# A decoder block's mixture of experts: a home on chip for every matrix of a team, and an earlier second team

## What was changed

The fourth down matrix of a team gets a home of its own in two halves: `d3_home` lies over tables that only attention and retention read, `d3_tail` lies in the work area. The first team's loads are ordered anew, some as quarters between the chunks of the projections. In the first pass the gather, its eviction and the gate matmuls go by pairs of steps, and a pair's quarter of the gate slots is loaded again as soon as it is read. Which team is second is read from `first_team`, made from the count of tokens for each expert; the loads read the table `order` from the third pass on. In the later passes all ups are released by `up_done` and all downs by `down_done[1]`, and the scatter stands ahead of the gates as a whole. Left out of the diff are declarations of semaphores and of small tiles.

```diff
 MASKED = -1e30
-D3_PIECES = ((0, 2), (2, 3), (3, 4))
...
-        slope = sb("slope", [P, 2])
         decay = sb("decay", [P, RET_HEADS, T])
         age = sb("age", [P, T])
+        d3_home = nc.alloc_sbuf_tensor_at("d3_home", [P, 2 * D], F32, offset=d3_at)
+        slope = sb("slope", [P, 2])
...
-        hidT = take(FT * P).rearrange("p (f s) -> p f s", f=FT)
-        take = carve([D + KT * T])
-        yS = take(D)
-        take = carve([2 * D + FF])
         onehot = take(TT * P).rearrange("p (a s) -> p a s", a=TT)
         gated = take(TT * P).rearrange("p (a s) -> p a s", a=TT)
+        d3_tail = take(2 * D)
+        take = carve([0])
+        hidT = take(FT * P).rearrange("p (f s) -> p f s", f=FT)
+        take = carve([KT * P])
...
@@ -350,9 +357,8 @@
                                                          spare[:, :]]
         MERGED = ((0, 1), (1, 2), (2, 4), (4, 6), (6, 8))
-        G_AT, U_AT, D_AT = (3, 4, 5, 10), (7, 0, 1, 2), (8, 9, 6, 0)
-        D_LAST = (8, 9, 6, 3)
+        G_AT, U_AT, D_AT = (3, 4, 5, 10), (7, 0, 1, 2), (8, 9, 6)
         def final_pass(eng):
...
@@ -385,8 +391,9 @@
                         sp.wait_ge(lo_ready, CH * Q + s + 1 - CH)
                     for m in range(2):
                         sp.dma_start(*piece(s, m)).then_inc(raw_loaded[s], 16)
-                    if behind is not None:
-                        quarter(behind[0], behind[1][:, bass.ds(s * 1024, 1024)], s)
+                    if fill is not None and fill[2][s] is not None:
+                        i = fill[2][s]
+                        quarter(fill[0], fill[1][:, bass.ds(i * 1024, 1024)], i)
             def columns_of(view, n_parts, width, i):
...
             sp.sem_inc(gate_loaded, 64)
+            def first_home(f):
+                row = slice(f * D, (f + 1) * D)
+                sp.dma_start(d3_home[:, row], wd_v[3][:, row]).then_inc(early, 16)
             def expert(view, p, j):
                 e = TEAM * p + j
@@ -441,49 +453,55 @@
             load_quad(Q_GATE, columns_of(gates_v, 2, 256, 0))
             sp.wait_ge(chunk_used, CH * Q_GATE)
+            sp.wait_ge(rat_ev, RET_HEADS)
+            first_home(0)
             quarter(U_AT[3], wu_v[3][:, bass.ds(0, 1024)], 0)
             with sp.Fori(1, GI) as i:
                 load_quad(Q_GATE + i, columns_of(gates_v, 2, 256, i), after_use=True)
                 quarter(U_AT[3], wu_v[3][:, bass.ds(i * 1024, 1024)], i)
-            sp.sem_inc(up_loaded, 16)
+            first_home(1)
             load_quad(Q_ATTN, full_rows(wattn_v, 0), after_use=True)
-            for m, (Q, view, c) in enumerate(((Q_WRET, wret_v, 0), (Q_WRET + 1, wret_v, CH),
-                                              (Q_OUT, wout_v, 0), (Q_OUT + 1, wout_v, CH))):
-                load_quad(Q, full_rows(view, c), after_use=True, behind=(D_AT[2], wd_v[2]) if m == 3 else None)
-                quarter(D_AT[1], wd_v[1][:, bass.ds(m * 1024, 1024)], m)
-            sp.sem_inc(down012_loaded, 32)
-            def load_last_down(p, done):
-                for m, (f, end) in enumerate(D3_PIECES):
-                    sp.wait_ge(up_done if m else up_half, done)
-                    words = slice(f * D, end * D)
-                    sp.dma_start(slots[D_AT[3]][:, words], expert(wd_v, p, 3)[:, words]).then_inc(down3_loaded[m], 16)
+            load_quad(Q_WRET, full_rows(wret_v, 0), after_use=True, fill=(D_AT[1], wd_v[1], (0, None, 1, None)))
+            quarter(D_AT[0], wd_v[0][:, bass.ds(2048, 1024)], 2)
+            load_quad(Q_WRET + 1, full_rows(wret_v, CH), after_use=True, fill=(D_AT[1], wd_v[1], (2, None, 3, None)))
+            quarter(D_AT[0], wd_v[0][:, bass.ds(3072, 1024)], 3)
+            sp.wait_ge(bA_ev, KT // 2)
+            load_quad(Q_OUT, full_rows(wout_v, 0), after_use=True, fill=(U_AT[0], wu_v[0], (None, 0, None, 1)))
+            load_quad(Q_OUT + 1, full_rows(wout_v, CH), after_use=True, fill=(D_AT[2], wd_v[2], (0, 1, 2, 3)))
+            sp.sem_inc(down_loaded, 48)
+            def load_tail(p):
+                sp.dma_start(d3_tail, expert(wd_v, p, 3)[:, 2 * D:4 * D]).then_inc(down_loaded, 16)
+            def load_ups_downs(p, done):
+                sp.wait_ge(up_done, done)
+                load_whole(p, wu_v, U_AT, range(TEAM), up_loaded)
+                sp.wait_ge(down_done[1], done)
+                load_whole(p, wd_v, D_AT, (0, 1, 2), down_loaded)
+                sp.dma_start(d3_home[:, :], expert(wd_v, p, 3)[:, 0:2 * D]).then_inc(down_loaded, 16)
+                load_tail(p)
             sp.wait_ge(b_ready, len(MERGED))
-            load_whole(0, wu_v, U_AT, (0,), up_loaded)
-            sp.wait_ge(chunk_used, CH * QUADS)
-            load_whole(0, wu_v, U_AT, (1, 2), up_loaded)
+            sp.dma_start(slots[U_AT[0]][:, 2048:4096], wu_v[0][:, 2048:4096]).then_inc(up_loaded, 16)
+            for s in range(CH):
+                sp.wait_ge(chunk_used, CH * (Q_OUT + 1) + s + 1)
+                words = slice(s * RAW, (s + 1) * RAW)
+                for j in (1, 2):
+                    sp.dma_start(slots[U_AT[j]][:, words], wu_v[j][:, words]).then_inc(up_loaded, 16)
             sp.wait_ge(x2_ev, 2 * TT)
-            load_whole(0, wd_v, D_AT, (0,), down012_loaded)
-            def refill(p, q, n, first=False):
-                if first:
-                    for h, done in enumerate((gate_half, gate_done)):
-                        sp.wait_ge(done, 1)
-                        for j in range(TEAM):
-                            words = slice(h * 2048, (h + 1) * 2048)
-                            sp.dma_start(slots[G_AT[j]][:, words], expert(wg_v, q, j)[:, words]).then_inc(gate_loaded, 16)
-                else:
-                    sp.wait_ge(gate_done, n + 1)
-                    load_whole(q, wg_v, G_AT, range(TEAM), gate_loaded)
-                load_last_down(p, n + 1)
-                load_whole(q, wu_v, U_AT, (0, 2, 3), up_loaded)
-                sp.wait_ge(down_done[1], n + 1)
-                load_whole(q, wu_v, U_AT, (1,), up_loaded)
-                load_whole(q, wd_v, D_AT, (0, 1, 2), down012_loaded)
+            sp.dma_start(slots[D_AT[0]][:, 0:2048], wd_v[0][:, 0:2048]).then_inc(down_loaded, 16)
+            sp.wait_ge(logits_done, 1)
+            load_tail(0)
+            sp.wait_ge(first_ready, 1)
+            q = sp.value_load(first_team[0:1, 0:1], min_val=0, max_val=1)
+            for k, end, done, count in ((0, 2, gate_part, 1), (2, 4, gate_part, 2), (4, KT, gate_done, 1)):
+                sp.wait_ge(done, count)
+                for j in range(TEAM):
+                    words = slice(k * FF, end * FF)
+                    sp.dma_start(slots[G_AT[j]][:, words], expert(wg_v, q, j)[:, words]).then_inc(gate_loaded, 16)
+            load_ups_downs(q, 1)
             sp.wait_ge(sched_ready, 2)
             sp.wait_ge(order_ready, 1)
...
@@ -491,26 +509,28 @@
                 return sp.value_load(order[0:1, 0, bass.ds(n, 1)], min_val=0, max_val=NP - 1)
             n_last = final_pass(sp)
-            refill(0, team_of(1), 0, first=True)
             with sp.Fori(1, n_last - 1) as n:
-                refill(team_of(n), team_of(n + 1), n)
+                p = team_of(n + 1)
+                sp.wait_ge(gate_done, n + 1)
+                load_whole(p, wg_v, G_AT, range(TEAM), gate_loaded)
+                load_ups_downs(p, n + 1)
             q = NP - 1
             sp.wait_ge(gate_done, n_last)
             load_whole(q, wg_v, G_AT, range(TEAM), gate_loaded)
-            load_last_down(team_of(n_last - 1), n_last)
-            load_whole(q, wu_v, U_AT, (0, 2, 3), up_loaded)
+            sp.wait_ge(up_done, n_last)
+            load_whole(q, wu_v, U_AT, range(TEAM), up_loaded)
             sp.wait_ge(down_done[1], n_last)
-            load_whole(q, wu_v, U_AT, (1,), up_loaded)
             def last_piece(j, at, n_words, loaded):
-                words = slice(at, at + n_words)
-                sp.dma_start(slots[D_LAST[j]][:, words], expert(wd_v, q, j)[:, words]).then_inc(loaded, 16)
-            for j in range(3):
+                if j < 3:
+                    to = slots[D_AT[j]][:, at:at + n_words]
+                else:
+                    to = d3_home[:, at:at + n_words] if at < 2 * D else d3_tail[:, at - 2 * D:at - 2 * D + n_words]
+                sp.dma_start(to, expert(wd_v, q, j)[:, at:at + n_words]).then_inc(loaded, 16)
+            for j in range(TEAM):
                 last_piece(j, 0, 2 * D, last_down[1])
-            sp.wait_ge(gate_done, n_last + 1)
-            last_piece(3, 0, 2 * D, last_down[1])
             for j in range(TEAM):
                 last_piece(j, 2 * D, D, last_down[2])
             for h in range(2):
...
@@ -941,7 +961,6 @@
                                   gateA[:, 2 * b:2 * b + 2, :], ALU.mult).then_inc(bA_ev, 1)
             for s in range(CH):
                 low(Q_WRET + 1, s, W_B)
-            low(Q_OUT, 0, W_B)
             dve.wait_ge(bA_ev, KT // 2)
             def weigh_branch(u):
@@ -967,6 +986,7 @@
```

(124 more changed lines are left out.)

## What the kernel has to compute

```python
h = rms_norm(x, g_mix)
proj = h @ w_in                                   # (256, 9728): q, k, v, retention, gates
o_attn = dilated_window_attention(...)            # three groups, merged by softmax weights
o_ret = silu(gr_swish) * group_norm(retention_chunkwise(...))
merged = sigmoid(gate_a) * (o_attn @ w_attn_branch) + sigmoid(gate_r) * (o_ret @ w_ret_branch)
x = x + merged @ w_out
h2 = rms_norm(x, g_ffn)
# hier_moe: top-1 group of 4, then top-2 of its 8 experts
gate = (g_val * g_onehot)[:, :, None] * e_gate[:, None, :]
for grp in range(4):
    a = einsum('nd,edf->enf', h2, wg[grp])        # each expert: 1024 x 512
    u = einsum('nd,edf->enf', h2, wu[grp])        # 1024 x 512
    hid = silu(a) * u * gate[:, grp].T[:, :, None]
    y = y + einsum('enf,efd->nd', hid, wd[grp])   # 512 x 1024
x = rms_norm(x + y, g_final)
```

## Baseline

| What | Before |
|---|---|
| median of three runs | 776.89 us |
| the profiled execution: its own time, its span in the trace | 775.78 us, 774.0 us |
| PE busy | 581.4 us (75%) |
| DVE busy, ACT busy | 241.1 us, 183.4 us |
| read from HBM, mean rate | 253.41 MB, 329 GB/s |
| PE idle, released by the loads of the down matrices | 175.6 us in 9 waits |
| mean granted clock of TensorE | 0.878 |

### Profiler output for the unedited kernel

How to read it: one execution, slowest core, us unless ns; L and a number is a source line. 1 busy time by engine, 2 the same in 40 slices (tenths; PEclk the granted TensorE clock), 3 DMA queues, 4 the chain that set the end, 5 groups by cost and what they waited for, 6 DMA issues and landing times.

```text
span 774.0 us, 10791 instructions
## 1 busy us (share of the span) xinstructions
PE 581.4 (75%) x4329; PEld 403.8 (52%) x4329; DVE 241.1 (31%) x407; ACT 183.4 (24%) x250; POOL 10.8 (1%) x31
## 2 busy tenths in 40 slices
PE   8999999999999999992960970970870870790795
PEld 8999999989899999840420320320320320320331
DVE  7668486746554457551010010010010010000001
ACT  5455453644425434420000000000000000000002
POOL 3000000000000000000000000000000000000000
PEclk9999999999999999997985895895895895795799
DMA  8966949555537667989999999999999999999995
GB/s 240 274 173 184 273 139 318 163 169 164 168 113 225 221 207 263 364 345 420 431 425 424 431 430 421 432 425 425 428 429 425 428 427 428 426 429 429 424 415 210
DMA packets 86538, 254.84 MB, mean 329 GB/s; under 512 B 8432, under 2 KB 57584, under 8 KB 74608
## 3 DMA queue, kind: packets, MB, share of 16 engines
q1 hardware_dynamic: 84000, 254.30, 85.4%
q10 hardware_dynamic: 2512, 0.18, 0.2%
HBM read 253.41 MB, written 1.05 MB: 329 GB/s over the span
## 4 chain that ended last, share of the span: by engine, by line
PE 64%; DMA 30%; DVE 2%; ACT 2%; issue 1%; SPq 1%; POOL 0%; POOLq 0%; DVEq 0%; ACTq 0%
PE ps L1157 63%; DMA ring<-in_w_down 29%; DVE low_part L766 1%; ACT work L632 1%; ACT high_part L596 1%; DMA ring<-in_w_out 0%; DMA store<-in_x 0%; SPq L508 0%; PE ps L1253 0%; DVE work L960 0%; DVE mid L954 0%; PE ps L1281 0%; PE ps L1363 0%; POOL rstd L539 0%; DVE hn L1135 0%
## 5 line engine op out<-in xcount | busy, mean ns | idle before, releaser
L1157 PE MATMUL ps<-store,work 128*32 128x512 f32 x128 | 71.7, 720 | 176.3 <-DMA ring<-in_w_down 175.6
L1157 PE MATMUL ps<-ring,work 128*32 128x512 f32 x896 | 184.5, 611 | 0.0
L1157 PEld LDWEIGHTS ps<-store,work 128*32 128x32 f32 x128 | 15.6, 130 | 224.7 <-DMA ring<-in_w_down 165.0
L1157 PE MATMUL ps<-hT,split 128*128 128x256 f32 x768 | 93.6, 284 | 0.0
L1157 PEld LDWEIGHTS ps<-hT,split 128*128 128x128 f32 x768 | 92.6, 192 | 0.8 <-issue 0.7
L769 DVE TENSOR_TENSOR split<-ring,split 128x768 fp32r<-128x768 f32 (+1 forms) x72 | 73.9, 1044 | 53.8 <-ACT split L596 53.7
L1073 DVE TENSOR_TENSOR work<-ps,gain_s 128x512 f32<-128x512 f32 x16 | 11.1, 692 | 247.9 <-PE ps L1157 247.9
L596 ACT ACTIVATE split<-ring 128x768 fp32r<-128x768 f32 (+1 forms) x72 | 65.0, 915 | 70.2 <-PE ps L1157 50.4
L1157 PE MATMUL ps<-split,hT 128*128 128x384 f32 (+1 forms) x384 | 80.4, 365 | 0.0
L1157 PEld LDWEIGHTS ps<-split,hT 128*128 128x128 f32 x384 | 68.8, 188 | 7.8
L1157 PE MATMUL ps<-hT_slot,work 128*32 128x512 f32 x128 | 71.7, 720 | 0.0
(11 more groups left out here) (197 smaller groups left out, 691.2 us busy)
## 6 DMA issues: line engine op xcount, KB each, us to landing
ring<-in_w_up SPq DMA_DIRECT2D x23, 2048.0 KB, 38.2
ring<-in_w_gate SPq DMA_DIRECT2D x18, 2048.0 KB, 24.9
ring<-in_w_in SPq DMA_DIRECT2D x80, 256.0 KB, 3.2
ring<-in_w_in SPq DMA_DIRECT2D x96, 192.0 KB, 4.2
mid<-in_w_up SPq DMA_DIRECT2D x8, 2048.0 KB, 34.1
store<-in_w_down SPq DMA_DIRECT2D x7, 2048.0 KB, 17.6
hT_slot<-in_w_down SPq DMA_DIRECT2D x6, 2048.0 KB, 21.8
oRT_slot<-in_w_down SPq DMA_DIRECT2D x6, 2048.0 KB, 26.2
```

Source lines behind the costliest of these rows:

```text
L1157: return pe.matmul(o, lhsT=l, rhs=r, start=start, stop=stop, skip_group_check=shared)
```

## On the chip

Run time went down by 0.94%.

The changed kernel takes 768.93 us, the median of five runs (768.46 to 771.68), against 776.89 us: a ratio of 0.9906, with a 95% interval from 0.9893 to 0.9919, a gain of 1% that is clear of the noise. The profiled execution took 771.68 us, with a span of 769.9 us in its trace; it was the slowest of the five, while the one of before (775.78 us) was the fastest of its own, so the two traces differ by only 4.1 us where the medians differ by 8.0.

The account below looks back on a forecast made before the run. The weight stream was taken to bound the kernel, by its remaining bytes and its start: 4.9 us (matrix moved) + 5.0 us (earlier start) = 9.9 us, less 0.5 us for delayed chunk loads, giving 767.5 us, range 764.5 to 771.0.

Parts of the forecast that it names:

- The weight stream sets the end, at about 427 GB/s: From 345 us to the last piece at 761.26 us the DMA engines are full; 12.74 us of tail follow.
- 2.1 MB moved ahead of the stream are worth 4.9 us: First team's fourth down matrix loads before the stream, where engines stand at 0.60 (260 to 280 us), saving 4.9 us.
- The first refill is issued at 336.7 us, 5.0 us earlier: First pass: the gate refill waits only for the count reduced at 333.01 us and the first quarter of gates.
- about 3 us for 8 gathers and 8 gate matmuls: First pass: PE work before the first gate refill, against 15.30 us for 16 gathers, 32 gate, 16 up matmuls before.
- Half a microsecond for chunk loads behind the added prefetch: Projections: 0.5 us taken off the gain because their chunk loads queue behind the added prefetch.
- Each quarter holds enough stream to reach the next release: First pass: each quarter of the gates holds 4.9 us of stream, enough to reach the next release.
- The queue might run dry once per team (781 us): Later passes: releases only by up_done and down_done lose 2 us in each of seven teams, 14 us; slower given 0.04.

## Looking back

### Why the prediction was near, and which term was mis-sized

The cause of the measured gain is that fewer bytes stand behind the start of the weight stream, and that the stream starts somewhat earlier. The kernel went from 776.89 to 768.93 us, 8.0 us less; the forecast was 767.5 us. The fourth down matrix alone is 4.75 us of it, by a run with that matrix put back. The rest, some 3 us, is what is left over for the earlier start, and with the refill held back until the order table is ready the whole gain was gone (777.18 us). At the start the forecast was too high. That the total came near rests on the executions that no trace shows: the two of the changed kernel that were profiled took 771.68 and 771.08 us, above the forecast's range (764.5 to 771.0), and their stream started hardly earlier than before.

- **The weight stream sets the end, at about 427 GB/s.** Right. After the change it runs at 428 GB/s from 400 to 730 us, and the tail behind the last piece is 12.75 us where it was 12.74. In all eight profiled executions of the study the span is the issue of the first gate refill plus 427.6 to 433.2 us, and where it falls in that range depends on the bytes still to load.
- **2.1 MB moved ahead of the stream are worth 4.9 us.** Right. With the fourth down matrix alone put back behind the first gate refill the kernel took 774.08 us against 769.33 us on the same chip, 4.75 us more, net of what the projections win back. In the traces it took 433.15 us from the first gate refill to the end with that matrix put back, and 428.05 and 428.08 us in the changed kernel: 5.1 us.
- **The first refill is issued at 336.7 us, 5.0 us earlier.** This is the term that was mis-sized. In the two profiled executions of the changed kernel the issue came at 341.85 and 341.22 us, at most about half a microsecond earlier than in before (341.76 and 341.69 us). The first gather started at 337.72 us instead of 333.15 us, and from there to the issue it took 4.1 us, not the 3.55 us that the forecast had. Its price of about 3 us for 8 gathers and 8 gate matmuls was too low: in the trace after they took 3.9 us (337.72 to 341.62 us), and an even share of the 15.30 us that 64 gathers and matmuls took before would have been 3.8 us. By the medians 2.5 to 3.3 us of the 5 are left (the gain of 8.0 us in the first measurement, or of 7.27 us beside the run with the matrix put back, less 4.75). The spans of the seven unprofiled executions (766.7 to 768.0 us) fit that: less 428 us they put the issue at 338.7 to 340.0 us, which is an estimate and not a row.
- **Half a microsecond for chunk loads behind the added prefetch.** Too small. The stage up to the last matmuls of the projection ended 2.27 us late in the trace after (they start at 316.94 us, not 314.67), and 3.18 us late in the second profiled execution (317.85 us). Of the 2.27 us, 1.68 us are there when the retention branch is first weighed (299.79 us, not 298.11). With the added prefetch put behind the projections that moment was 298.03 us, so the added loads caused it; with the two loads into the new home taken out from among the chunks, PE was busy for 5.00 of the 5 us from 265 us, not 4.21. The rest, 0.59 us, comes behind that moment and not from the loads: with the prefetch put behind the projections that stretch stayed as long (17.16 us from the weighing to the last matmuls; after 17.15, before 16.56). The change puts the low part of an output chunk (1.13 us in the chain) on VectorE between the weighings there, the likely reason, which no run tests alone.
- **A cost that the forecast did not have: the clock.** In the profiled executions of the changed kernel the granted clock fell to its lower level, 1.2 GHz, between 330 and 336 us, and identity matmuls that stand ahead of the token counts took 5.47 us, not 2.82. From the last matmuls of the projection to the placing of tokens it took 20.23 us, not 17.93. Of two profiled executions it cost 2.3 us in one and 0.8 us in the other. With one of these matmuls moved behind the first gates the stretch was 17.94 us although the clock fell, the issue came at 339.04 us and the span was 767.1 us; the median of that kernel, 770.57 us, was no lower than the changed kernel's, so what unprofiled executions lose there is not known.
- **The added prefetch ahead pays all the same.** With it put behind the projections the first refill was issued 3.4 to 4.1 us earlier than in the changed kernel's traces, at 337.80 us, and still the kernel took 771.74 us, 2.41 us more: the DMA engines were full with the loads put back.
- **Each quarter holds enough stream to reach the next release.** Right: the third refill was issued at 350.40 us, and the DMA engines stood at 1.00 from 345 to 350 us. But they moved 343 GB/s there, where before they moved 424, a cost that the forecast did not have. From the first refill to the end it took 432.24 and 432.71 us before, and 433.15 us in the changed kernel with the fourth down matrix late as in before; by that the cost is below a microsecond. No run isolates it.
- **The queue might run dry once per team (781 us).** It did not: the engines stand at 1.01 from 400 to 730 us.

The early knowledge of the second team matters more inside the change than against the kernel before. With the refill made to wait for the order table again the kernel took 777.18 us, level with before: the refill then came 8.01 us later than before in the trace, 4.76 us of it because the first gather started late and 3.25 us behind that, where two pairs of gates now stand ahead of the table.

### What to carry to other kernels

Where one stream is full to the end, count the bytes that are still to come when it starts for good and find the instruction that starts it; in this kernel, moving PE's waits about in the later passes moved no time. A load moved into a gap of an earlier stage is worth its stream time less what it delays the chain to that start, so follow that chain through every stage that the moved load passes. Look at what stands in an in-order queue ahead of a latency-critical result: six instructions of identity matmuls took 2.82 us at full clock, and were done before the result was there, but 5.47 us at half, and the result waited. Moving a third of them behind it took that wait out of one trace; the median of the runs showed no gain.

### What the runs showed of the hardware

A single core drew 428 GB/s from HBM for 330 us (400 to 730 us of the kernel after). The Trainium skill, "HBM Reference", section Specifications (TRN2), says that a core streaming alone measures about 425 GB/s, bounded by its 16 DMA engines; the trace agrees with 428 GB/s and the engines at 1.01.

The granted clock fell in the five profiled executions in which added prefetch stood among the projections' chunks, and in none of the three without it (before twice, and the kernel with the prefetch behind the projections). In the trace after, PE was busy for all of the 10 us ahead of the fall (320 to 330 us) and had stood still for 0.80 of the 5 us from 300 us; but the kernel with the prefetch behind the projections stood still for 0.83 us in those same 5 us and kept its clock. What made it fall is therefore not settled. The rows show 1.00 and 0.50 and mixtures of the two over a stretch. The Trainium skill, "TensorE: Matmul & The Clock Gate", section Part 1, gives 1.2 and 2.4 GHz as the two states of the clock gate; the trace agrees in that the identity matmuls took 5.47 us against 2.82, a factor of 1.94.
